# A two-layer hybrid kernel: branch outputs turned in place, and a ring of four weight slots instead of three

## The chip, the cores and the metric

The kernel runs on one core of a Trainium2 chip. The metric is device time in microseconds (us) of one execution; three runs of the kernel before took 2916.49 to 2918.86 us, median 2918.79. The engines are TensorE (PE in the profile; PEld is its weight load), VectorE (DVE), ScalarE (ACT), GpSimd (POOL) and SyncE (SP, which here only issues DMAs).

## The reference, cut to what matters

Two layers (`DEPTH = 2`) run over 256 context tokens and 256 latent tokens of width 1024, all in float32. The second layer needs only the latent tokens' output.

```python
for l in range(DEPTH):
    x, ctx = trunk_layer(x, ctx, ..., need_ctx=(l < DEPTH - 1))

def trunk_layer(...):
    mod = split(silu(c) @ w_mod + b_mod)              # 6 x 1024 columns, for latent and context
    p   = split_proj(modulate(x, ...) @ w_in)         # all projections, merge gates (3 x 1024) among them
    y_gla = gla_branch(p)                             # gated linear attention, 512 wide
    y_att = attn_branch(p)                            # windowed softmax attention, 512 wide
    y_ssd = ssd_branch(p)                             # state-space branch, 1024 wide
    g = sigmoid(p['merge'] + gate_b)
    merged = g[0] * (y_gla @ w_br_a) + g[1] * (y_att @ w_br_b) + g[2] * (y_ssd @ w_br_c)
    x = x + gate1 * (merged @ w_out)
    return x + gate2 * moe_ffn(modulate(x, ...))      # 16 experts, top 2, w1/w3/w2 of 1024 x 1024
```

## The kernel before, in words

The five engines each have an instruction stream written out in program order (`pe_layer`, `act_layer`, `dve_layer`, `pool_layer`, and for SP `sp_stream`, `sp_experts`, `sp_rest`); semaphores alone couple them. Tokens are held as four tiles of 128 (`TT = 4`; layer 1's outputs need tiles 2 and 3 only). One large SBUF tile, `arena`, is cut by hand into regions that are used again for one tensor after another; `xb` (the rows of x) also serves as scratch between its uses.

Weights outside the experts pass through `ring`: `RING` slots of 2 MB (8 x 512 columns of float32 on 128 partitions). `plan()` lists the blocks in the order in which PE uses them and gives block n slot n mod RING. `sp_stream` issues the load of block n once PE has finished the last group that reads block n - RING; each load is one DMA of up to 2048 KB. The order of blocks in layer 0 is mod 0 to 3, xbc 0, mod 4, 5, xbc 1, mod 6, 7, xbc 2, mod 8, 9, dt, mod 10, 11, qk, gates, v, attq, attkv, z 0, z 1, the merge gates' first block, r, the other five blocks of merge gates, and then, with the next layer's mod blocks in between: a0, mod 0, 1, a1, mod 2, 3, b0, mod 4, 5, b1, mod 6, 7, c0, c1, out 0, out 1, mod 8 to 11. Here a, b and c are the halves of `w_br_a`, `w_br_b` and `w_br_c`; a and b blocks have 1024 KB. Only after the last of these does SP go on to `sp_experts`, which loads the first expert's slots 0 and 1 when all tiles of x are updated, and the others after the first gather of tokens.

A PE group (`pe_group`, L862 and for mod blocks L822) is eight matmuls (four for a and b products) into one of two PSUM banks in turn; it waits for its block to land and for the bank of the group before last to be read out. Mod groups are read out by DVE (`keep_mod`, L1985), and so are products.

The 24 gate groups of a layer (kind `gate`, index (j, i) for branch j and 128 columns i) are fillers: `gla_gates` and `gates_at` place them between steps of the GLA branch (places `ready`, `last`, `kv`, `scores`), in the preparation of attention (`prep`), half a group at a time in the attention loop (`loop`), and behind it (`end`). ACT reads each out through a tanh into the place that `gate_home` names.

Then `pe_turn_y` transposes the three branch outputs (`ys` 1024 wide, `yg` and `att` 512 wide, tokens on partitions), and ACT and DVE copy each turned 128 x 512 piece from PSUM into `yT`, a region of 8192 columns with features on partitions and the 512 tokens of a feature block side by side. The products read `yT` as moving operand (128 x 512; 128 x 256 in layer 1), and DVE multiplies by the gate and adds into `merged`. POOL loads x again into `xb` and the modulation rows into `gate_bc` during this stage (wait at L734 to L739), stores x and the normed rows at its end (L745, L748), and, after DVE's routing, scatters token numbers (`tok_scratch<-tok_id`, L759), reads the list back (L764) and gathers the first expert's rows (L771). PE's expert stage starts on that gather.

Of the kernel before, what the change touches and what calls it, by code (L numbers as in the profile page):

```python
# [12 lines left out]
P = 128  # L13
D = 1024
KO = D // P
# [69 lines left out]

COLS = {"norm1": (0, 8), "norm2": (8, 8), "conv_w": (16, 60), "conv_b": (76, 12), "gate_b": (88, 24)}
NCOLS = 112
RING = 3
SLOT_W = 512
EARLY = 8  # L90
NSTREAM = 2
# [14 lines left out]

def gla_gates(l):

    return ({"ready": 0, "last": 1, "kv": 1, "scores": 1, "prep": (1, 1)} if l < NL - 1 else
            {"ready": 1, "last": 2, "kv": 2, "scores": 2, "prep": (2, 1)})  # L110


def gates_at(l, place):

    at = 0
    for name, n in gla_gates(l).items():
        for part, m in enumerate(n if isinstance(n, tuple) else (n,)):
            if place == ((name, part) if isinstance(n, tuple) else name):
                return [divmod(g, KO) for g in range(at, at + m)]
            at += m  # L120
    if place == "loop":
        return [divmod(g, KO) for g in range(at, 3 * KO - 1)]
    return [divmod(3 * KO - 1, KO)]


def z_order(l, tiles, step):
# [5 lines left out]
def plan_layer(l):  # L132


    tiles = list(range(TT)) if l < NL - 1 else [2, 3]
    out = []

    def add(kind, indices, owner=l):
        out.extend((kind, index, owner) for index in indices)

    def mods(numbers):
        if l == 0:
            add("mod", numbers)
    mods(range(FIRST_MODS))
    for b in range(3):
        add("xbc", range(b * 4, b * 4 + 4))
        mods(late_mods(b))
    add("dt", range(TT))
    mods(late_mods(3))
    add("qk", range(4))  # L150
    add("gates", [0])
    add("v", range(TT))
    add("attq", tiles)
    add("attkv", range(TT))
    add("z", z_order(l, tiles, 0))
    add("gate", gates_at(l, "ready"))
    for step in range(1, TT):
        add("z", z_order(l, tiles, step))
    for place in ("last", "kv", "scores"):
        add("gate", gates_at(l, place))  # L160
    add("r", tiles)
    for place in (("prep", 0), ("prep", 1), "loop", "end"):
        add("gate", gates_at(l, place))
    for j in range(3):
        for half in range(2):
            add("prod", [(j, half * 4 + i) for i in range(4)])

            if l < NL - 1:
# [64 lines left out]
def build(nc, I, out):  # L233
    loads, groups, find = plan()
    with ExitStack() as ctx:
# [26 lines left out]
        tok_id = sb("tok_id", [P, TT], U32)  # L262
        zero_idx = sb("zero_idx", [P, NE + XTRA + 1], U32)
        extra = sb("extra", [P, 16], I32)
        arena = sb("arena", [P, 26624])
        ps = ctx.enter_context(nc.psum_tensor("ps", [P, 8, 512], F32))


# [43 lines left out]
        bcT = region(14336, 4, TOK)  # L312
        b_tm = region(16384, TT, 256)
        TMP = 17408
        MERGED = 22528
        xn = region(TMP, TT, D)
        junk = region(TMP + 4096, D)

# [40 lines left out]
        kT2 = region(16384, 2, TOK)  # L359
        pb = [region(17408 + i * 512, 512) for i in range(2)]  # L360
        pT = [region(18432 + i * 512, 4, P) for i in range(2)]
        rope = [[region(at, 640), region(at + 640, 640)] for at in (MERGED + 5 * TOK, 8192)]
        kdup = region(4096, TT, 2, 2, 64)
        squares = region(19456, 512)
        ass = sm(TT, 10)
        nmax = sm(TT * 8)
        rsum = sm(TT * 8)

        yT = region(14336, 16, TOK)
        merged = region(MERGED, KO, TOK)  # L370
        gate_e = [region(4096 + i * 512, 512) for i in range(2)]
        gate_bc = region(8192, 2, D)

        def gate_home(l, j, i):

            if j == 0:
                a, b = span_of(l)
                return merged[:, i, a:b]
            if l == NL - 1:
                return merged[:, i, 0:256] if j == 1 else region(i * 256, 256)  # L380
            if j == 1:
                return gg[:, i, :] if i < 4 else region((i - 4) * TOK, TOK)
            return region(2048 + i * TOK, TOK) if i < 6 else att[:, :, 512 + (i - 6) * P:512 + (i - 5) * P]

        def shaped(ap, like):
            return ap if len(like.shape) == 2 else view(ap, TT, P)
# [270 lines left out]
        def pool_layer(pool, link, l):  # L657
# [68 lines left out]
                bias_load(pool, l + 1)  # L726
            if l:
                pool.wait_ge(s("xd_saved", l), count("xd_saved", l, 16 * TT))
            else:

                pool.wait_ge(s("merge_acc", 0), count("merge_acc", 0, 4))
            for t in tiles:
                if l == 0:
                    src = (I["ctx"][0] if t < 2 else I["x"][0])[(t % 2) * P:(t % 2 + 1) * P, :]  # L734
# [70 lines left out]
        def pe_group(pe, l, kind, index, part=None):  # L805
# [12 lines left out]
            if kind == "mod":  # L818

                for k in range(KO):  # L820
                    for j, q in enumerate(QUARTERS):
                        ins = pe.matmul(ps[q, g["bank"], 0:P], cond[:, k, :], w[:, k, j * P:(j + 1) * P],  # L822
                                        start=(k == 0), stop=(k == KO - 1))
                ins.then_inc(stream_full, 1)
                return
            elif kind in ("xbc", "qk"):
                i = index % 4
                if not for_outputs(kind, index):
                    a, b = 0, TOK
                dst = ps[:, g["bank"], 0:b - a]  # L830
                left, right = lambda k: w[:, k, i * P:(i + 1) * P], lambda k: hT[:, k, a:b]
            elif kind == "gates":

                for k in range(KO):
                    for d in range(2):
                        for half in range(2):
                            lo = 32 * (2 * d + half)
                            ins = pe.matmul(ps[lo:lo + 16, g["bank"], 0:CTX], w[:, k, d * 16:(d + 1) * 16],
                                            hT[:, k, half * CTX:(half + 1) * CTX], start=(k == 0), stop=(k == KO - 1))
                ins.then_inc(stream_full, 1)  # L840
                return
            elif kind in ("dt", "v", "attq", "attkv", "z", "r"):
                t = index[1] if kind == "z" else index
                n_cols = {"dt": 32, "attkv": 256}.get(kind, 512)
                dst = ps[:, g["bank"], 0:n_cols]
                left, right = lambda k: hT[:, k, t * P:(t + 1) * P], lambda k: w[:, k, 0:n_cols]
            elif kind == "gate":
                i = index[1] % 4
                dst = ps[:, g["bank"], 0:b - a]
                left, right = lambda k: w[:, k, i * P:(i + 1) * P], lambda k: hT[:, k, a:b]  # L850
            elif kind == "prod":
                j, i = index[0], index[1] % 4
                row = (0, 4, 8)[j]
                ks = (4, 4, 8)[j]
                dst = ps[:, g["bank"], 0:b - a]
                left, right = lambda k: w[:, k, i * P:(i + 1) * P], lambda k: yT[:, row + k, a:b]
            else:
                t = index[1]
                dst = ps[:, g["bank"], :]
                left, right = lambda k: merged[:, k, t * P:(t + 1) * P], lambda k: w[:, k, :]  # L860
# [112 lines left out]
        def pe_gla(pe, l):  # L973
# [11 lines left out]
                    pe_group(pe, l, "gate", index)  # L985
            for _, index in z_groups(l, 0):
                pe_group(pe, l, "z", index)
            fill("ready")
            pe.wait_ge(s("g_ready", l), count("g_ready", l, 1))

            def running(t):
# [138 lines left out]

        def y_source(t, c):
            if c < 2:
                return ys[:, t, c * 512:(c + 1) * 512], 8 + 4 * c
            if c == 2:
                return yg[:, t, :], 0
            return att[:, t, 0:512], 4

        def pe_turn_y(pe, l):
            tiles = tiles_of(l)
            pe.wait_ge(s("branches_final", l), count("branches_final", l, 1))  # L1140
            for n in range(4 * len(tiles)):
                src, _ = y_source(*y_part(l, n))
                if n == 3 * len(tiles):
                    pe.wait_ge(s("o_done", l), count("o_done", l, len(tiles)))
                if n >= 4:
# [264 lines left out]
        def act_layer(act, l):  # L1410
# [59 lines left out]
            rms(act, ass[:, t0:, 0:8], ass[:, t0:, 0:8], HD).then_inc(s("ar_ready", l), 1)  # L1470
            act.wait_ge(s("neg_ready", l), count("neg_ready", l, 1))
            act_z(act, l, 0)
            act_gates(act, l, "ready")
            for t in range(TT):
                act.wait_ge(s("b_done", l), count("b_done", l, t + 1))
                act.activation(eb[:, 0], eb[:, 0], ACT.Exp)
# [74 lines left out]
            act.wait_ge(s("o_full", l), count("o_full", l, 8 * n_t))  # L1551
            act_gates(act, l, "end")
            for n in range(0, 4 * n_t, 2):
                t, c = y_part(l, n)
                _, f = y_source(t, c)
                act.wait_ge(s("yt_full", l), count("yt_full", l, n + 1))
                act.activation(yT[:, f:f + 4, t * P:(t + 1) * P], view(ps[:, 4 + n % 4, :], 4, P), ACT.Copy)\
                    .then_inc(s("yt_act", l), 1)
            for n, t in enumerate(tiles):
                act.wait_ge(s("x_tile", l), count("x_tile", l, n + 1))  # L1560
# [223 lines left out]
        def dve_gla(dve, link, l):  # L1784
            tiles = tiles_of(l)

            def att_prep(t):
# [3 lines left out]
                if t >= 2:  # L1791
                    cos = view(K("cos"), 2, 64)[:, t - 2, :]
                    sin = view(K("sin"), 2, 2, 2, 16)[:, t - 2]
                    rt, ru = rope[l]
                    r3 = view(rt[:, 0:n * 64], n, 64)
                    link(dve.tensor_tensor(r3, x3, bc_mid(cos, n), ALU.mult))

# [16 lines left out]
            for t in range(TT):  # L1814
                lo, n = heads(l, t)
                x3 = view(att[:, t, lo * 64:640], n, 64)
                r3 = view(rope[l][0][:, 0:n * 64], n, 64)
# [115 lines left out]
        def dve_merge(dve, link, l):  # L1933
            tiles = tiles_of(l)
            for n in range(1, 4 * len(tiles), 2):
                t, c = y_part(l, n)
                _, f = y_source(t, c)
                dve.wait_ge(s("yt_full", l), count("yt_full", l, n + 1))
                dve.tensor_copy(yT[:, f:f + 4, t * P:(t + 1) * P], view(ps[:, 4 + n % 4, :], 4, P))\
                    .then_inc(s("yt_dve", l), 1)  # L1940
            a, b = span_of(l)
            w = b - a
# [310 lines left out]
```

## Time and profile before

| | |
|---|---|
| three runs | 2916.49, 2918.79, 2918.86 us |
| the profiled execution | 2917.48 us, of which the span of instructions is 2915.7 us |
| mean granted clock of PE | 0.942 of full speed |
| busy | PE 2631.5 us (90%), DVE 693.4 (24%), ACT 454.9 (16%), POOL 199.8 (7%) |
| instructions on PE | 27098 matmuls |
| moved by DMA | 633.54 MB, mean 217 GB/s |
| chain that ended last | PE 80%, DMA 6%, DVE 6%, issue 5%, ACT 2% |

The profile cuts the span into 40 slices of 73 us:

```profile
PE   4898889999989969999999929998999689999995
PEclk7989999999999879999999959999999789999998
DMA  8431011011173279999999750211314299999994
```

Each digit is a tenth of full. Layer 0 up to its experts fills the first 14 slices, its experts the slices to the 23rd; layer 1 begins in the 24th, and its experts are the last eight. In the expert stages PE and the DMA engines are both busy at nine tenths or more; in between, DMA is busy at a tenth to three tenths while PE is busy at eight or nine tenths.

### The profile page before, as it was taken

Reading aid. Unit: us, or ns where it says so; the run is one execution under the profiler, and the core shown is the slowest. Engines: PE = TensorE matmul, PEld = TensorE weight load, DVE = VectorE, ACT = ScalarE, POOL = GpSimd, SP = SyncE. Lnnn points to the kernel's source line nnn. Section 1 sums busy time; section 2 is a strip of 40 time slices with the busy share of each in tenths; the row PEclk is TensorE's granted clock in tenths of the full one; section 3 lists DMA queues with packets and bytes.
Section 4 is the critical chain, followed back from the end, with each engine's and each line's share of the span. In section 5 each row is a group of like instructions: output and inputs, shape, how many; then the busy total and the mean of one; then the engine's idle time right before and its main releaser. Section 6 shows DMA issues by size and latency. Waiting matters only on the chain.

```text
span 2915.7 us, 59274 instructions
## 1 busy us (share of the span) xinstructions
PE 2631.5 (90%) x27098; PEld 1601.1 (55%) x27098; DVE 693.4 (24%) x1420; ACT 454.9 (16%) x782; POOL 199.8 (7%) x189
## 2 busy tenths in 40 slices
PE   4898889999989969999999929998999689999995
PEld 2455654555544545666666514764778346666663
DVE  2424564211231320000000044346412300000001
ACT  2111113152200200000000022214240100000000
POOL 2002010003000020000000010110020000000000
PEclk7989999999999879999999959999999789999998
DMA  8431011011173279999999750211314299999994
GB/s 311 172 121 44 30 58 58 25 64 42 59 264 140 88 259 409 406 410 400 406 400 395 288 227 31 74 62 54 116 58 173 87 362 411 411 412 398 396 404 163
DMA packets 143217, 633.54 MB, mean 217 GB/s; under 512 B 13696, under 2 KB 28832, under 8 KB 108288
## 3 DMA queue, kind: packets, MB, share of 16 engines
q1 hardware_dynamic: 114832, 575.17, 50.8%
q0 software_dynamic: 13040, 43.36, 4.2%
q10 hardware_dynamic: 15232, 13.38, 1.3%
q8 instruction: 86, 1.41, 0.2%
q14 instruction: 27, 0.22, 0.0%
HBM read 605.00 MB, written 26.86 MB: 217 GB/s over the span
## 4 chain that ended last, share of the span: by engine, by line
PE 80%; DMA 6%; DVE 6%; issue 5%; ACT 2%; POOL 1%; ACTq 0%; POOLq 0%; DVEq 0%; SPq 0%
PE ps L862 33%; PE ps L1206 22%; PE ps L1231 11%; DMA arena<-in_w 2%; PE ps L1086 1%; PE ps L923 1%; PE ps L909 1%; PE ps L1190 1%; DMA ring<-in_w_mod 1%; PE ps L1110 1%; PE ps L1053 1%; PE ps L1219 1%; DVE hT L1635 1%; DMA ring<-in_w_in 1%; DMA arena<-y_scratch,slot_idx 1%
## 5 line engine op out<-in xcount | busy, mean ns | idle before, releaser
L1206 PE MATMUL ps<-arena,hT 128*32 128x256 f32 x13056 | 718.9, 382 | 6.2 <-DMA arena<-in_w 4.0
L1206 PEld LDWEIGHTS ps<-arena,hT 128*32 128x32 f32 x13056 | 420.3, 111 | 293.2 <-issue 7.8
L862 PE MATMUL ps<-hT,ring 128*128 128x512 f32 (+1 forms) x1280 | 482.8, 530 | 17.0 <-DMA ring<-in_w_in 10.9
L862 PEld LDWEIGHTS ps<-hT,ring 128*128 128x128 f32 x1280 | 244.5, 194 | 214.9 <-issue 183.3
L862 PE MATMUL ps<-ring,hT 128*128 128x512 f32 (+2 forms) x768 | 284.0, 528 | 3.0 <-DVE arena L1985 1.7
L2109 DVE TENSOR_TENSOR hT<-ps,arena 128x768 f32<-128x768 f32 x34 | 32.6, 958 | 1049.4 <-ACT arena L1585 1049.4
L862 PEld LDWEIGHTS ps<-ring,hT 128*128 128x128 f32 x768 | 145.4, 210 | 125.8 <-issue 122.2
L1231 PE MATMUL ps<-arena,hT 128*32 128x256 f32 x3264 | 187.2, 386 | 8.0 <-ACT hT L1589 8.0
L1231 PE MATMUL ps<-xb,hT 128*32 128x256 f32 x3264 | 182.3, 379 | 0.0
L862 PE MATMUL ps<-arena,ring 128*128 128x512 f32 (+1 forms) x512 | 171.3, 496 | 9.7 <-DMA ring<-in_w_br_b 3.7
L1231 PEld LDWEIGHTS ps<-arena,hT 128*32 128x32 f32 x3264 | 104.2, 111 | 78.0 <-issue 12.4
L1231 PEld LDWEIGHTS ps<-xb,hT 128*32 128x32 f32 x3264 | 106.0, 110 | 70.1
L862 PEld LDWEIGHTS ps<-arena,ring 128*128 128x128 f32 x512 | 98.5, 193 | 79.8 <-issue 61.8
L1585 ACT ACTIVATE arena<-ps 128x768 f32<-128x768 f32 x34 | 27.6, 811 | 590.3 <-PE ps L1206 590.2
L771 POOL DMA_INDIRECT hT<-h_scratch,tok_idx x36 | 32.7, 909 | 1045.9 <-PE ps L1190 985.2
L822 PE MATMUL ps<-ring,cond 128*2 128x128 f32 x1536 | 56.9, 316 | 42.9 <-DMA ring<-in_w_mod 38.7
L1914 DVE TENSOR_REDUCE small<-ps 128x1 f32<-128x512 f32 (+1 forms) x48 | 28.9, 603 | 269.4 <-PE ps L1089 178.4
L862 PE MATMUL ps<-ring,arena 128*128 128x512 f32 x192 | 83.3, 593 | 3.1 <-issue 1.8
L1575 ACT ACTIVATE arena<-ps 128x768 f32<-128x768 f32 x34 | 27.6, 812 | 369.9 <-PE ps L1231 369.9
L1381 ACT ACTIVATE arena<-ps 128x512 f32<-128x512 f32 (+1 forms) x54 | 29.7, 550 | 351.0 <-PE ps L862 351.0
L873 PE MATMUL ps<-consts,arena 128*128 128x128 f32 x112 | 22.2, 367 | 63.4 <-DVE arena L1628 49.5
L1190 PE MATMUL ps<-consts,hT 96*128 96x96 f32 x288 | 41.5, 289 | 37.6 <-DMA hT<-h_scratch,tok_idx 37.6
(290 smaller groups left out, 2197.5 us busy)
## 6 DMA issues: line engine op xcount, KB each, us to landing
arena<-in_w SPq DMA_DIRECT2D x170, 2048.0 KB, 10.3
xb<-in_w SPq DMA_DIRECT2D x34, 2048.0 KB, 10.6
ring<-in_w_in SPq DMA_DIRECT2D x30, 2048.0 KB, 8.0
ring<-in_w_mod SPq DMA_DIRECT2D x24, 2048.0 KB, 12.6
y_scratch<-arena ACTq DMA_DIRECT2D x136, 96.0 KB, 7.7
ring<-in_w_br_c SPq DMA_DIRECT2D x4, 2048.0 KB, 9.6
ring<-in_w_out SPq DMA_DIRECT2D x4, 2048.0 KB, 9.1
ring<-in_w_br_a SPq DMA_DIRECT2D x4, 1024.0 KB, 5.2
```

Of the source, the lines that this page charges most:

```text
L771: pool.indirect_dma_start(xg[0:CAP, :], None, h_dram, bass.IndirectOffsetOnAxis(ap=idx, axis=0))\
L822: ins = pe.matmul(ps[q, g["bank"], 0:P], cond[:, k, :], w[:, k, j * P:(j + 1) * P], start=(k == 0), stop=(k == KO - 1))
L862: ins = pe.matmul(dst, left(k), right(k), start=(k == 0), stop=(k == ks - 1))
L909: ins = pe.matmul(ps[:, SPREAD[kq % 3], i * P:(i + 1) * P], da[:, t, h:h + 1].to_broadcast([P, P]), tri[d], start=True, stop=True)
L923: ins = pe.matmul(ps[:, 5 + h // 8, (h % 8) * SP:(h % 8 + 1) * SP], mm[kq % 2][:, i * P:(i + 1) * P], xw[q % 2][d][:, h * SP:(h + 1) * SP] ...
L1053: ins = pe.matmul(dst, a, b, start=(n == 0), stop=(n == len(terms) - 1))
L1086: ins = pe.matmul(ps[:, 4 + n % 2, 0:w], a, kT2[lo:lo + 64, h // 4, 0:w], start=True, stop=(t < 2), skip_group_check=True)
L1190: ins = pe.transpose(ps[:, k // 4, (k % 4) * CAP:(k % 4 + 1) * CAP], xg[0:CAP, k::KO], ident[0:CAP, 0:CAP])
L1206: ins = pe.matmul(ps[32 * q:32 * q + 32, 2 + g, m * 256:(m + 1) * 256], xT[:, k, g * 32:(g + 1) * 32], ex_slot[slot][:, kk, q * 256:(q + 1 ...
L1231: ins = pe.matmul(ps[32 * q:32 * q + 32, 5 + g // 2, (g % 2) * 256:(g % 2 + 1) * 256], hidT[:, g * 2 + odd, q_in * 32:(q_in + 1) * 32], ex ...
L1381: act.activation(dst, ps[:, bank, 0:w], ACT.Copy, scale=scale).then_inc(free["act"], 1)
L2109: dve.tensor_tensor(hid, ps[:, 2:2 + NG32, 256:512], silu_h, ALU.mult).then_inc(s("hid_ready", l), 1)
```

## The change

`RING` is 4. The space comes from `arena`, which shrinks from 26624 to 22528 columns: `yT` is gone. The evacuations behind `pe_turn_y` write each turned piece over the piece it was read from, and a product reads its moving operand from `ys`, `att` or `yg` as a block of 128 columns out of each token tile, strided by 1024, 768 or 512 columns. `merged` moves to the columns of the GLA branch's q, k and v, `gate_bc` to those of `yg`, and the rotary embedding's scratch to columns 0 to 1279. As gates of branch 0 live in `merged`, they can't be made before GLA has ended: `gate_sequence` puts gates of branch 1 first, the place `ready` is dropped, and layer 0 keeps four gates for `end`. POOL's reload of x and `gate_bc` now waits for four accumulations of the merge in both layers.

```diff
-RING = 3
+RING = 4
 def gla_gates(l):
-    return ({"ready": 0, "last": 1, "kv": 1, "scores": 1, "prep": (1, 1)} if l < NL - 1 else
-            {"ready": 1, "last": 2, "kv": 2, "scores": 2, "prep": (2, 1)})
+    return ({"last": 1, "kv": 1, "scores": 1, "prep": (1, 0)} if l < NL - 1 else
+            {"last": 2, "kv": 2, "scores": 2, "prep": (1, 1)})
+def gate_sequence(l):
+    early = KO // 2 if l < NL - 1 else KO
+    return ([(1, i) for i in range(early)] + [(0, i) for i in range(KO)] + [(1, i) for i in range(early, KO)]
+            + [(2, i) for i in range(KO)])
 def gates_at(l, place):
...
-    if place == "loop":
-        return [divmod(g, KO) for g in range(at, 3 * KO - 1)]
-    return [divmod(3 * KO - 1, KO)]
+    behind = 4 if l < NL - 1 else 1
+    return every[at:-behind] if place == "loop" else every[-behind:]
...
-        arena = sb("arena", [P, 26624])
+        arena = sb("arena", [P, 22528])
...
-        yT = region(14336, 16, TOK)
-        merged = region(MERGED, KO, TOK)
+        merged = region(0, KO, TOK)
-        gate_bc = region(8192, 2, D)
+        gate_bc = region(12288, 2, D)
...
-            else:
-                pool.wait_ge(s("merge_acc", 0), count("merge_acc", 0, 4))
+            pool.wait_ge(s("merge_acc", l), count("merge_acc", l, 4))
...
-                row = (0, 4, 8)[j]
+                turned = (yg, att, ys)[j]
                 ks = (4, 4, 8)[j]
-                dst = ps[:, g["bank"], 0:b - a]
-                left, right = lambda k: w[:, k, i * P:(i + 1) * P], lambda k: yT[:, row + k, a:b]
+                dst = view(ps[:, g["bank"], 0:b - a], (b - a) // P, P)
+                left, right = lambda k: w[:, k, i * P:(i + 1) * P], lambda k: turned[:, a // P:, k * P:(k + 1) * P]
...
-                act.activation(yT[:, f:f + 4, t * P:(t + 1) * P], view(ps[:, 4 + n % 4, :], 4, P), ACT.Copy)\
+                act.activation(y_source(*y_part(l, n)), ps[:, 4 + n % 4, :], ACT.Copy)\
```

PE's instructions in layer 1 around the first step of GLA. L997 (L1003 after) is the running sum of the decay gates, which waits for DVE's step `g_ready`; the 128x256 group is the gate of place `ready`. Before:

```order
L980 MATMUL ps<-gate_w,arena 128x256 x7
L862 MATMUL ps<-ring,hT 128x512 [waits free_act,landed2]
L862 MATMUL ps<-ring,hT 128x512 x7
L862 MATMUL ps<-hT,ring 128x256 [waits free_act,landed0]
L862 MATMUL ps<-hT,ring 128x256 x7
L997 MATMUL ps<-consts,xb 128x128 [waits dve_step]
```

After:

```order
L987 MATMUL ps<-gate_w,arena 128x256 x7
L869 MATMUL ps<-ring,hT 128x512 [waits free_act,landed3]
L869 MATMUL ps<-ring,hT 128x512 x7
L1003 MATMUL ps<-consts,xb 128x128 [waits dve_step]
L1003 MATMUL ps<-consts,xb 128x128 x7
```

The gate group between the z group and the running sum is gone.

PE's instructions in layer 0 at the preparation of attention: L1070 and L1072 (L1076 and L1078 after) transpose q and k of one token tile, L1086 (L1092) is the first score. Before:

```order
L1072 MATMUL ps<-consts,arena 128x128 x2
L862 MATMUL ps<-hT,ring 128x512 [waits free_act,landed1]
L862 MATMUL ps<-hT,ring 128x512 x7
L1070 MATMUL ps<-consts,arena 128x128 [waits qk_turned,att_prep]
L1070 MATMUL ps<-consts,arena 128x128 x3
```

After:

```order
L1078 MATMUL ps<-consts,arena 128x128 x2
L1076 MATMUL ps<-consts,arena 128x128 [waits qk_turned,att_prep]
L1076 MATMUL ps<-consts,arena 128x128 x3
L1078 MATMUL ps<-consts,arena 128x128 x2
L1092 MATMUL ps<-arena 128x256 [waits gy_done,qk_turned]
```

The gate group between the second and the third tile's transposes is gone; it is issued behind the attention loop now.

## Rows read from the trace of the kernel before

**Rows 1.** Waits, all of the span: engine line <- releaser: us in total, times, longest.

```profile
PE ps L822 <- DMA ring<-in_w_mod: 38.7, 7, 13.5
PE ps L862 <- DMA ring<-in_w_in: 10.9, 3, 5.0
PE ps L862 <- DMA ring<-in_w_br_b: 3.7, 2, 2.1
PE ps L862 <- DMA ring<-in_w_br_c: 2.7, 1, 2.7
```

**Rows 2.** Timeline, 87 to 107 us: start, us, engine line [idle before <-releaser].

```profile
87.14 0.37 SPq L545 DMA_DIRECT2D ring<-in_w_in  x1
87.47 3.68 PE L822 MATMUL ps<-ring,cond 128*2 128x128 f32 x128
91.44 2.40 DVE L1985 TENSOR_TENSOR arena<-ps,arena 2x128 f32<-2x128 f32 x8
96.11 10.04 PE L862 MATMUL ps<-hT,ring 128*128 128x512 f32 x16 [4.97 <-DMA ring<-in_w_in]
...
106.42 7.03 PE L862 MATMUL ps<-hT,ring 128*128 128x512 f32 x16
```

**Rows 3.** Timeline, PE at xbc block 2 and at the qk block.

```profile
136.11 8.82 PE L862 MATMUL ps<-hT,ring 128*128 128x512 f32 x16 [4.00 <-DMA ring<-in_w_in]
...
193.60 29.43 PE L862 MATMUL ps<-hT,ring 128*128 128x512 f32 x64 [1.92 <-DMA ring<-in_w_in]
```

**Rows 4.** Timeline of PE, layer 0's merge, and one window: PE, PEld, DVE, ACT, POOL, clock, DMA share, GB/s.

```profile
815.46 14.00 PE L862 MATMUL ps<-arena,ring 128*128 128x512 f32 x32 [1.64 <-DMA ring<-in_w_br_a]
...
835.20 15.70 PE L862 MATMUL ps<-arena,ring 128*128 128x512 f32 x32 [2.13 <-DMA ring<-in_w_br_b]
...
856.06 14.00 PE L862 MATMUL ps<-arena,ring 128*128 128x512 f32 x32 [1.56 <-DMA ring<-in_w_br_b]
870.51 1.93 PE L822 MATMUL ps<-ring,cond 128*2 128x128 f32 x64 [0.45 <-DMA ring<-in_w_mod]
875.81 2.69 PE L822 MATMUL ps<-ring,cond 128*2 128x128 f32 x64 [3.38 <-DMA ring<-in_w_mod]
881.19 58.09 PE L862 MATMUL ps<-arena,ring 128*128 128x512 f32 x128 [2.69 <-DMA ring<-in_w_br_c]
...
852.00:889.00 37.00, 28.93 (x264) 15.00 (x257) 10.56 (x25) 0.00 (x0) 3.21 (x6) 0.86 1.04 386
```

**Rows 5.** Layer 0's routing: timeline of SP, POOL's wait, scatter's landing; then both in layer 1.

```profile
999.87 32.13 SPq L545 DMA_DIRECT2D ring<-in_w_mod  x2
1032.04 35.22 SPq L561 DMA_DIRECT2D arena<-in_w  x4
...
POOL tok_idx L764 <- DMA tok_scratch<-tok_id,slot_idx: 11.3, 1, 11.3
...
tok_scratch<-tok_id,slot_idx POOLq DMA_INDIRECT x8, 10.1
...
POOL tok_idx L764 <- DMA tok_scratch<-tok_id,slot_idx: 3.8, 1, 3.8
...
tok_scratch<-tok_id,slot_idx POOLq DMA_INDIRECT x4, 3.0
```

**Rows 6.** Timeline of PE, layer 1, ahead of the first running sum of GLA.

```profile
1989.93 8.63 PE L862 MATMUL ps<-ring,hT 128*128 128x512 f32 x16
1998.39 3.62 PE L862 MATMUL ps<-hT,ring 128*128 128x256 f32 x16
2003.34 2.05 PE L997 MATMUL ps<-consts,xb 128*128 128x128 f32 x16 [1.33 <-DVE xb L1827]
```

**Rows 7.** Timeline of PE, layer 0, the first score of attention.

```profile
587.43 0.70 PE L1086 MATMUL ps<-arena 64*128 64x256 f32 x2 [1.07 <-ACT arena L1503]
```

**Rows 8.** Timeline of PE: turning the outputs in layer 0, and all products of layer 1.

```profile
788.26 7.15 PE L1149 MATMUL ps<-consts,arena 128*128 128x128 f32 x64
...
2205.05 55.49 PE L862 MATMUL ps<-arena,ring 128*128 128x256 f32 x256 [0.83 <-ACT arena L1557]
```

More of the change, by code:

```diff
@@ L107, in gla_gates @@
 def gla_gates(l):
-    return ({"ready": 0, "last": 1, "kv": 1, "scores": 1, "prep": (1, 1)} if l < NL - 1 else
-            {"ready": 1, "last": 2, "kv": 2, "scores": 2, "prep": (2, 1)})
+    return ({"last": 1, "kv": 1, "scores": 1, "prep": (1, 0)} if l < NL - 1 else
[4 more added lines that the diff above has]
+            + [(2, i) for i in range(KO)])
 def gates_at(l, place):
-    at = 0
+    at, every = 0, gate_sequence(l)
     for name, n in gla_gates(l).items():
@@ L118, in gates_at @@
             if place == ((name, part) if isinstance(n, tuple) else name):
-                return [divmod(g, KO) for g in range(at, at + m)]
+                return every[at:at + m]
             at += m
-    if place == "loop":
-        return [divmod(g, KO) for g in range(at, 3 * KO - 1)]
-    return [divmod(3 * KO - 1, KO)]
+    behind = 4 if l < NL - 1 else 1
+    return every[at:-behind] if place == "loop" else every[-behind:]
 def z_order(l, tiles, step):
@@ L155, in plan_layer @@
     add("z", z_order(l, tiles, 0))
-    add("gate", gates_at(l, "ready"))
     for step in range(1, TT):
@@ L314, in build @@
         TMP = 17408
-        MERGED = 22528
         xn = region(TMP, TT, D)
@@ L361, in build @@
         pT = [region(18432 + i * 512, 4, P) for i in range(2)]
-        rope = [[region(at, 640), region(at + 640, 640)] for at in (MERGED + 5 * TOK, 8192)]
+        rt, ru = region(0, 640), region(640, 640)
+        att_squares = region(14336, 640)
         kdup = region(4096, TT, 2, 2, 64)
@@ L367, in build @@
         rsum = sm(TT * 8)
-        yT = region(14336, 16, TOK)
-        merged = region(MERGED, KO, TOK)
+        merged = region(0, KO, TOK)
         gate_e = [region(4096 + i * 512, 512) for i in range(2)]
-        gate_bc = region(8192, 2, D)
+        gate_bc = region(12288, 2, D)
         def gate_home(l, j, i):
+            a, b = span_of(l)
             if j == 0:
-                a, b = span_of(l)
                 return merged[:, i, a:b]
             if l == NL - 1:
-                return merged[:, i, 0:256] if j == 1 else region(i * 256, 256)
+                return gg.rearrange("p a b -> p (a b)")[:, i * 256:(i + 1) * 256] if j == 1 else region(19968 + i * 256, 256)
             if j == 1:
-                return gg[:, i, :] if i < 4 else region((i - 4) * TOK, TOK)
-            return region(2048 + i * TOK, TOK) if i < 6 else att[:, :, 512 + (i - 6) * P:512 + (i - 5) * P]
+                return gg[:, i, :] if i < 4 else region((4096, 4608, 19968, 20480)[i - 4], TOK)
+            if i < 3:
+                return region(20992 + i * TOK, TOK)
+            if i < 5:
+                return att[:, :, 512 + (i - 3) * P:512 + (i - 2) * P]
+            return region(14336 + (i - 5) * TOK, TOK)
         def shaped(ap, like):
@@ L987, in pe_gla @@
                 pe_group(pe, l, "z", index)
-            fill("ready")
             pe.wait_ge(s("g_ready", l), count("g_ready", l, 1))
@@ L1132, in y_source @@
             if c < 2:
[L1133 to L1136, printed above, removed]
+                return ys[:, t, c * 512:(c + 1) * 512]
+            return yg[:, t, :] if c == 2 else att[:, t, 0:512]
         def pe_turn_y(pe, l):
@@ L1141, in pe_turn_y @@
             for n in range(4 * len(tiles)):
-                src, _ = y_source(*y_part(l, n))
+                src = y_source(*y_part(l, n))
                 if n == 3 * len(tiles):
@@ L1472, in act_layer @@
             act_z(act, l, 0)
-            act_gates(act, l, "ready")
             for t in range(TT):
@@ L1553, in act_layer @@
             for n in range(0, 4 * n_t, 2):
-                t, c = y_part(l, n)
-                _, f = y_source(t, c)
                 act.wait_ge(s("yt_full", l), count("yt_full", l, n + 1))
-                act.activation(yT[:, f:f + 4, t * P:(t + 1) * P], view(ps[:, 4 + n % 4, :], 4, P), ACT.Copy)\
+                act.activation(y_source(*y_part(l, n)), ps[:, 4 + n % 4, :], ACT.Copy)\
                     .then_inc(s("yt_act", l), 1)
@@ L1793, in att_prep @@
                     sin = view(K("sin"), 2, 2, 2, 16)[:, t - 2]
-                    rt, ru = rope[l]
                     r3 = view(rt[:, 0:n * 64], n, 64)
@@ L1816, in dve_gla @@
                 x3 = view(att[:, t, lo * 64:640], n, 64)
-                r3 = view(rope[l][0][:, 0:n * 64], n, 64)
+                r3 = view(att_squares[:, 0:n * 64], n, 64)
                 link(dve.tensor_tensor(r3, x3, x3, ALU.mult))
@@ L1935, in dve_merge @@
             for n in range(1, 4 * len(tiles), 2):
-                t, c = y_part(l, n)
-                _, f = y_source(t, c)
                 dve.wait_ge(s("yt_full", l), count("yt_full", l, n + 1))
-                dve.tensor_copy(yT[:, f:f + 4, t * P:(t + 1) * P], view(ps[:, 4 + n % 4, :], 4, P))\
+                dve.tensor_copy(y_source(*y_part(l, n)), ps[:, 4 + n % 4, :])\
                     .then_inc(s("yt_dve", l), 1)
```

## The prediction

> **What bounds the kernel.** I read the page first: PE is busy for 90% of the span and carries 80% of the chain that ended last, so outside the experts a microsecond is won only where PE stands still or runs at its lower clock. Then PE's waits [rows 1]: four kinds come from ring loads. The 38.7 us on mod blocks hold the first load of all (13.5) and three more of the start; the 10.9 us are three waits in layer 0's projections; br_b and br_c belong to layer 0's merge. None lies in layer 1. Last the timelines around these waits [rows 2 to 5], for what PE would meet once a load is early. In the expert stages PE and DMA are both full; the ring isn't used there, and the change doesn't touch them.
>
> **Start, nothing.** The fourth load is issued at once instead of after mod 0. But on SP's queue it stood behind mods 1 and 2, which were still arriving, so its landing doesn't move. I count 0.
>
> **Projections of layer 0, 12.5 us.** Xbc 1 is issued at 87.14, when xbc 0 ends, and only two short mod groups (3.68 us) cover its 9 us of landing [rows 2]. With four slots it is issued when mod 3 ends, 46 us earlier, and is there. What is late next is PSUM: the first xbc 1 group needs the bank of mod 4, which DVE reads out in four of its eight instructions from 91.44, so by 91.44 + 1.2 = 92.7. PE starts at 92.7 instead of 96.11: 3.4 us. The group then took 10.04 us against 7.03 one group later: it began at 1.2 GHz after a gap of 5 us. After a gap of 1.6 the products kept 2.4 GHz twice (14.00 after 1.64 and 1.56) and lost it at 2.13 (15.70) [rows 4]; the new gap is 1.6, so I take these 3.0 too. Xbc 2 repeats the pattern with the same DVE work: 4.00 of wait becomes 1.6, 2.4 us, and 8.82 - 7.03 = 1.8 of clock [rows 3]. The qk block's wait of 1.92 goes [rows 3]; its slow start stays, as the small dt matmuls ahead of it are unchanged. 3.4 + 3.0 + 2.4 + 1.8 + 1.9 = 12.5. Bounds: 7.7 without the clock, 14.5 if qk's clock (29.43 for 64 against 4 x 6.9) comes as well.
>
> **Merge of layer 0, 8.8 us.** Without load waits, a0 starts at 796.2 and each 1024 KB block takes 13.9, each mod pair 3.7: c0 would be wanted at 796.2 + 4 x 17.6 = 866.6 instead of 881.19 [rows 4]. a1 to b1 are issued a block earlier and land in time. c0 doesn't: mod 6 waits for b0's end at 845.4, and behind it come mod 7, c0 and, from POOL's queue, six loads of 512 KB (x again and gate_bc, released by the same products). That is 9.4 MB at the 386 GB/s of this stretch [rows 4], 24.4 us, and some 2.6 from last byte to PE (136.1 - 128.1 at xbc 2, less 2.1 MB at that rate): 872.4. Gain 881.2 - 872.4 = 8.8, c's slow start (58.09 against 56) kept. Bounds: 7, if the collision is worse, and 16.6 = 14.6 + 2.0, if it isn't there.
>
> **Routing of layer 0, 7.5 us.** This is off the ring's own waits. Mod 11 was issued only when mod 8 had been used, and SP's loads of the first expert's slots stood behind it, at 1032.04 [rows 5]. So 6 MB ran beside POOL's scatter of token numbers, which took a median 10.1 us to land, and POOL waited 11.3 before it could read the list, with PE waiting for the gather. In layer 1, where the expert slots had landed before the scatter, it is 3.0 and 3.8. After the change mod 11 is issued when out 1 ends, near 1000, the expert slots right behind, and with x's store they are 8.4 MB from 999.9 on, landed by 1024, before the time at which they began. Gain 11.3 - 3.8 = 7.5. Bounds 0 (eight scatters against layer 1's four may be what costs) and 8. The expert stage behind it only moves earlier: all its further loads start on the gather.
>
> **Moved gates, a cost of 6.0 us.** Layer 1's `ready` gate (3.62 busy, 3.45 from start to start, as a busy time contains the last matmul's pipelined end of some 0.16) lay ahead of a wait for DVE [rows 6]. Gone from there it saves nothing, since g_ready doesn't move, and in the loop, where PE has no waits, it costs 3.45. The gap grows from 1.3 to 4.8 us, the size after which PE fell to 1.2 GHz at 96 and 136 us: up to 1.75 (8.63 against 6.88 is such a start). Together 5.2; bounds 3.4 and 7. The gate taken from `prep` in layer 1 ran without a wait behind it and does so in the loop: 0. Layer 0's second `prep` gate covered ACT's copies of q and k; without it the third tile waits for the first one's copies, 0.8 us beside the 1.07 that stands there now [rows 7]; bounds 0.3 and 1.2. Its four gates at the end add no work, and the scores, turns and values of the two loop steps that lose a filler have their operands a step earlier: 0.
>
> **The rest, 0.** Turned pieces are as large as before and go where they came from; 64 transposes and their copies (7.15 us) stay [rows 8]. Layer 1's reload of x starts some 20 us later, at the twelfth product, and is needed 40 us after that, behind the merge. The strided moving operand appears in no row. From the favourable side it is free; the nearest row, 128-column matmuls of 0.112 us in the turning, makes four of them 0.447 against 0.437 for a product: 2.6 us for 256 in layer 0, 1.7 for layer 1's. I take 0 and keep 4.3 as the near bound.
>
> The Trainium skill (Advanced Engine Details and Errata, Memory Cachelines) says that a non-contiguous access pattern in PSUM slows matmuls significantly, and that SBUF wants accesses to stay within a cacheline. The new PSUM view is four blocks that lie side by side, and the SBUF runs are 128 floats, so by the rule the sum stays; were the views counted as broken up, it would be the rival below. No run here shows it yet.
>
> **Sum.** 12.5 + 8.8 + 7.5 - 5.2 - 0.8 = 22.8 us off the profiled execution's 2917.5: 2894.7. The median of the runs is 1.3 higher, so I say 2895.
>
> **Rivals.**
> Slower: the strided operand is read at half rate. Place: the products, 56 + 56 us in layer 0 (128 matmuls of 0.437 twice) and 55.5 in layer 1 [rows 4, 8], 167 in all. Price 167, so 3062; it decides from 22.8 / 167 = 14% of slowing on. For it: nothing in the trace reads so. Against: each run is as long as a transpose's operand, which streams at 0.112. 5%.
> The routing gives nothing: the scatter is slow because there are eight of them. 2902.5. For it: half as many in layer 1. Against: DMA was full in the one and idle in the other. 11%. By the Trainium skill (DMA: Bandwidth & Descriptors, Queues, rings and completion order) a DMA engine takes turns between queues packet by packet; then a few small writes would wait little for 6 MB beside them, which speaks for this rival; the 10.1 against 3.0 speaks the other way, and I go by the rows.
> The clock isn't kept at xbc 1 and 2, since the new 1.6 us gaps are near the 2.1 that lost it: 4.8 less, 2899.5. 14%.
> No collision at c0, because POOL's loads take a small share: 7.8 more, 2887. 12%.
> The ring brings under 6 us, as each wait moves to DVE's read-out of mod groups: that needs all gaps to be refilled, while in the merge DVE has read the first mod out 0.4 us before PE asks. 2912. 5%.
> The forecast itself 53%.
>
> **How the numbers follow.** Best ends: 14.5 + 16.6 + 8 - 3.4 - 0.3 = 35.4, 2882. Worst of the known ones: 7.7 + 7 + 0 - 7 - 1.2 = 6.5, 2911; two of them together are rare, with the operand's 4.3 I stop at 2908. Range 2882 to 2908. A measurement of this kernel can tell 0.2% (5.8 us) from no change. Faster by more: the forecast and three rivals, 0.90; within: 0.05; slower: 0.05.
>
> **What would show it.** Right: no wait of L862 (now L869) on w_in; xbc 1 starting near 92.7 behind a DVE wait of 1.6; 14.0 us for each a and b block; one wait on br_c of some 5 us; POOL's wait for the scatter near 4; in layer 1 a wait of some 5 on g_ready; products at 437 ns. Wrong: products above 450 ns, a scatter still at 11, or PE waiting in the attention loop.

## The result, and the profile after

Five runs of the changed kernel took 2885.53 to 2890.75 us, median 2887.91, beside five of the kernel before with median 2918.61: a ratio of 0.9895, 95% interval 0.9881 to 0.9908. That is 30.7 us or 1.05% faster; 2895 was predicted, with a range of 2882 to 2908. The profiled execution took 2888.91 us, of which the span is 2887.1 (2915.7 before, so 28.6 less). PE is busy for 2623.5 us (2631.5 before).

PE's waits in the changed kernel (engine line <- releaser: us in total, times, longest):

```profile
PE ps L829 <- DMA ring<-in_w_mod: 29.6, 5, 13.1
...
PE ps L869 <- DVE arena L1983: 5.1, 3, 1.7
...
PE ps L1003 <- DVE xb L1827: 4.9, 1, 4.9
...
PE ps L869 <- DMA ring<-in_w_br_c: 2.0, 1, 2.0
PE ps L1092 <- ACT arena L1506: 2.0, 2, 1.1
```

Against [rows 1]: the waits on w_in and w_br_b are gone, and so is the 1.64 on w_br_a [rows 4]. Two short waits on DVE stand in place of two of those on w_in (the third of the row, 1.74 ahead of the dt group, was there before as well). One wait on w_br_c is left, and layer 1's wait ahead of the running sum (L1003, which is L997 before) has grown from 1.33 [rows 6] to 4.9.

To see where the 28.6 us went, I take seven points that both programs have, and the end, and subtract their times, so that each stage stands by itself: the first xbc group; the first 128x128 matmul behind the 32 columns of the block `gates` (L838, now L845; 230.51 before, 218.49 after); the first transpose of the branch outputs; the first out group; the turning of the first gathered rows (L1190, now L1194); layer 1's first gate_w matmul; its first product.

| stage, us | before | after | gain | predicted |
|---|---|---|---|---|
| to the first xbc group | 56.90 | 55.49 | 1.4 | 0 |
| projections, up to `gates` | 173.61 | 163.00 | 10.6 | 12.5 |
| branches, attention | 557.75 | 557.95 | -0.2 | -0.8 |
| turning and merge | 152.87 | 143.19 | 9.7 | 8.8 |
| out, norm, routing | 125.43 | 115.74 | 9.7 | 7.5 |
| experts, layer 1's start | 917.91 | 917.19 | 0.7 | 0 |
| layer 1, gate_w to products | 220.58 | 223.77 | -3.2 | -5.2 |
| products to the end | 710.65 | 710.77 | -0.1 | 0 |

The timeline of PE in the changed kernel, projections (start, us, engine line, in brackets the idle time before it and its releaser; the trace has two entries for each float32 matmul of the program, so a group of eight is x16):

```profile
86.13 3.67 PE L829 MATMUL ps<-ring,cond 128*2 128x128 f32 x128
91.42 7.11 PE L869 MATMUL ps<-hT,ring 128*128 128x512 f32 x16 [1.61 <-DVE arena L1983]
...
126.23 7.11 PE L869 MATMUL ps<-hT,ring 128*128 128x512 f32 x16 [1.74 <-DVE arena L1983]
...
180.01 27.73 PE L869 MATMUL ps<-hT,ring 128*128 128x512 f32 x64
...
213.15 5.41 PE L845 MATMUL ps<-hT,ring 128*16 128x256 f32 x64
```

Both xbc blocks wait 1.6 to 1.7 us for DVE instead of 4 to 5 for their load [rows 2, 3], and both first groups take 7.11 where 10.04 and 8.82 stood: the clock stayed. The qk block came without a wait and faster than before (27.73 for 29.43). But the block `gates` behind it (L845) now ran at the lower clock, 5.41 for 3.65 before.

And the merge of layer 0:

```profile
837.00 14.00 PE L869 MATMUL ps<-arena,ring 128*128 128x512 f32 x32
850.93 1.93 PE L829 MATMUL ps<-ring,cond 128*2 128x128 f32 x64
855.50 3.35 PE L829 MATMUL ps<-ring,cond 128*2 128x128 f32 x64 [2.64 <-DMA ring<-in_w_mod]
860.89 56.90 PE L869 MATMUL ps<-arena,ring 128*128 128x512 f32 x128 [2.04 <-DMA ring<-in_w_br_c]
919.63 27.70 PE L869 MATMUL ps<-ring,arena 128*128 128x512 f32 x64 [1.84 <-issue]
```

Against [rows 4], the a and b blocks (14.00 for 32 entries, 437 ns each, as before) and the mod groups between them follow each other without a gap; mod 7 and c0 still wait for their loads.

### The profile page after: what moved, and what is told of

Its sections match the earlier page's. It is cut to its first block, busy times and chain, and to the rows that moved or that the text cites. A ratio compares the mean times of both kernels' runs of the same rounds, so it can differ in the third digit from the quotient of the medians.

```text
span 2887.1 us, 59275 instructions
## 1 busy us (share of the span) xinstructions
PE 2623.5 (91%) x27098; PEld 1600.0 (55%) x27098; DVE 692.4 (24%) x1420; ACT 454.8 (16%) x782; POOL 199.6 (7%) x189
## 4 chain that ended last, share of the span: by engine, by line
PE 81%; DVE 6%; DMA 5%; issue 5%; ACT 1%; POOL 1%; SPq 0%; ACTq 0%; POOLq 0%; DVEq 0%
PE ps L869 33%; PE ps L1210 22%; PE ps L1235 11%; DMA arena<-in_w 2%; PE ps L1092 1%; PE ps L930 1%; PE ps L916 1%; PE ps L1194 1%; PE ps L1116 1%; DMA ring<-in_w_mod 1%; PE ps L1059 1%; PE ps L1223 1%; DVE hT L1636 1%; DMA ring<-in_w_br_c 1%; DMA arena<-y_scratch,slot_idx 1%
## 5 line engine op out<-in xcount | busy, mean ns | idle before, releaser
L869 PE MATMUL ps<-hT,ring 128*128 128x512 f32 (+1 forms) x1280 | 475.3, 524 | 9.7 <-DVE hT L1636 6.4
L1235 PEld LDWEIGHTS ps<-arena,hT 128*32 128x32 f32 x3264 | 104.0, 111 | 78.2 <-issue 12.5
L1194 PE MATMUL ps<-consts,hT 96*128 96x96 f32 x288 | 41.5, 289 | 36.2 <-DMA hT<-h_scratch,tok_idx 36.2
## 6 DMA issues: line engine op xcount, KB each, us to landing
ring<-in_w_mod SPq DMA_DIRECT2D x24, 2048.0 KB, 11.3
ring<-in_w_br_c SPq DMA_DIRECT2D x4, 2048.0 KB, 11.8
```

Of the source, the lines that this page charges most:

```text
L869: ins = pe.matmul(dst, left(k), right(k), start=(k == 0), stop=(k == ks - 1))
L1194: ins = pe.transpose(ps[:, k // 4, (k % 4) * CAP:(k % 4 + 1) * CAP], xg[0:CAP, k::KO], ident[0:CAP, 0:CAP])
L1235: ins = pe.matmul(ps[32 * q:32 * q + 32, 5 + g // 2, (g % 2) * 256:(g % 2 + 1) * 256], hidT[:, g * 2 + odd, q_in * 32:(q_in + 1) * 32], ex ...
```

## The experiments

**E1: three slots, all else as changed.**

```
-RING = 4
+RING = 3
```

> The changed kernel with three ring slots: turning in place, strided operand and moved gates stay. Theory (the gain is the fourth slot's, the moved gates cost what layer 1's trace shows): the waits on w_in, w_br_a, w_br_b return with before's sizes (10.9 us in 3), c0 starts some 20 us later than in the changed kernel against the start, POOL's wait for the scatter is 11 again; time = 2918.6 + 3.1 (layer 1) - 0.2 (layer 0's prep) = 2921.5, range 2920 to 2923. The prediction's own working: gates 6.0, so 2924.6. Rival (turning in place or the moved reload brings the gain, not the slots): under 2905. The first xbc group tells whether the 1.4 us at the start hang on the ring (then 56.9) or on chance (55.5).

Measured 2919.84 us, ratio to before 1.0009 (1.0000 to 1.0019), 2.7 us above the kernel before, whose median beside these runs was 2917.12. That is the forecast difference of 2.9, though the time itself lies 0.2 below the stated range. The waits were back:

```profile
PE ps L869 <- DMA ring<-in_w_in: 10.7, 3, 5.0
...
PE ps L1003 <- DVE xb L1827: 4.8, 1, 4.8
...
PE ps L869 <- DMA ring<-in_w_br_b: 4.2, 2, 2.6
...
PE ps L869 <- DMA ring<-in_w_br_c: 2.6, 1, 2.6
...
PE ps L869 <- DMA ring<-in_w_br_a: 1.6, 1, 1.6
```

Its stages are before's within 0.3 us up to the out groups (projections 173.38, branches 557.78, turning and merge 153.12), and layer 1 is the changed kernel's 223.77. So the gain is the fourth slot's; turning in place and the new addresses bring and cost nothing that shows, and the moved gates cost the 3.2 us of layer 1, as this run's theory had it and not the 6.0 of the prediction. In one point it missed: POOL's wait for the scatter, in layer 0, was 9.5 and not 11.

**E2: POOL's reload in layer 0 after c0.**

```
-            pool.wait_ge(s("merge_acc", l), count("merge_acc", l, 4))
+            pool.wait_ge(s("merge_acc", l), count("merge_acc", l, 4 if l else 12))
```

> The changed kernel, but in layer 0 POOL loads x again and gate_bc after the 12th accumulation of the merge (c0's end), not the 4th (b0's end). Theory (3 MB of POOL's loads collide with mod 6, mod 7 and c0): the waits of 2.64 on mod 7 and 2.04 on c0 go, c's first groups run at the full clock (56.0 for 56.9), so 4.7 to 5.6 us off: 2888 - 5 = 2883, c0 10.0 us after b1's end at the latest, no new wait on x at the end of the merge. Rival 1 (SP's own 6 MB behind b0's end are what is late, POOL's loads take a small share): waits stay above 3 us together, 2887. Rival 2 (x comes too late for the first out tile, or POOL's loads now hit out 0): a wait of over 5 us at the merge's end, 2890 or more.

Measured 2881.99 us, ratio to before 0.9881 (0.9865 to 0.9898). The timeline of PE there:

```profile
842.14 14.00 PE L869 MATMUL ps<-arena,ring 128*128 128x512 f32 x32
856.08 3.67 PE L829 MATMUL ps<-ring,cond 128*2 128x128 f32 x128
859.68 55.20 PE L869 MATMUL ps<-arena,ring 128*128 128x512 f32 x128
916.72 27.70 PE L869 MATMUL ps<-ring,arena 128*128 128x512 f32 x64 [1.84 <-issue]
```

Both waits are gone, and no new one stands ahead of the out groups. Turning and merge took 135.13 us against 143.19, so the collision was worth 8.1 us, more than the 4.7 to 5.6 expected here: I had left out that mod 7 ran mostly at the lower clock behind its gap (mod 6 and 7 took 1.93 + 3.35 for 3.67, 1.6 us; from 855 to 860 us the changed kernel's granted clock was 0.66) and that all of c lost 1.7 (56.90 for 55.20). With 2.64 and 2.04 of wait that is 8.0. The medians differ by 5.9, or by 4.4 when each is taken against the kernel before that ran beside it, and the intervals of the two ratios overlap. So what shows the 8 us is the stage: 135.13 here and in E4, against 143.2 to 143.8 in the four comparable traces with the early reload (the changed kernel's, E3, E6, E8). This run's profiled execution lost 3.4 us in the branches (561.35; between 400 and 500 us the granted clock was 0.93, and 0.98 in the changed kernel's), as E6's did too without the edit.

**E3: layer 1's gate back ahead of the running sum.** Gate (1, 0) of layer 1 gets a home in columns of `ys` that belong to tile 0, which layer 1 doesn't use.

```
-            {"last": 2, "kv": 2, "scores": 2, "prep": (1, 1)})
+            {"ready": 1, "last": 2, "kv": 2, "scores": 2, "prep": (1, 1)})
...
+            if l == NL - 1 and (j, i) == (1, 0):
+                return region(8192, 256)
...
+            if l:
+                fill("ready")
             pe.wait_ge(s("g_ready", l), count("g_ready", l, 1))
```

> The changed kernel with layer 1's gate group back ahead of the first running sum of GLA (its home is 256 columns of the rows of tile 0, which layer 1 does not use; the rotary scratch of layer 1 moves for it). Theory from the trace of the changed kernel: PE's wait of 4.86 for g_ready goes back to 1.3, and the loop has one group fewer: 3.1 to 3.45 us less, 2888 - 3.3 = 2884.7; the slow clock behind the gap (running sum 3.53 for 2.05) was hidden, as the next z group had waited 1.22 for ACT anyway. The prediction's working (gap costs the clock too): 5.2 less, 2882.8. Rival (the gate's read-out by ACT there delays eb): 2888 or more.

Measured 2883.78 us, ratio to before 0.9893 (0.9877 to 0.9910). Stage for stage it is the theory: gate_w to products took 220.58 us, to the hundredth what it took before the change. First this run's timeline, then the changed kernel's:

```profile
1957.30 8.62 PE L873 MATMUL ps<-ring,hT 128*128 128x512 f32 x16
1965.76 3.62 PE L873 MATMUL ps<-hT,ring 128*128 128x256 f32 x16
1970.71 2.05 PE L1009 MATMUL ps<-consts,xb 128*128 128x128 f32 x16 [1.34 <-DVE xb L1836]
1973.98 7.11 PE L873 MATMUL ps<-ring,hT 128*128 128x512 f32 x16 [1.22 <-ACT arena L1399]
```

```profile
1958.10 8.55 PE L869 MATMUL ps<-ring,hT 128*128 128x512 f32 x16
1971.51 3.53 PE L1003 MATMUL ps<-consts,xb 128*128 128x128 f32 x16 [4.86 <-DVE xb L1827]
1974.87 7.03 PE L869 MATMUL ps<-ring,hT 128*128 128x512 f32 x16
```

With the gap of 4.86 the running sum does run at the lower clock, 3.53 for 2.05. But behind it stood a wait of 1.22 for ACT, and that wait is what shrank: from the sum's start to the next z group it is 3.27 with the gate and 3.36 without.

**E4: both.** The edits of E2 and E3 together.

> The changed kernel with both edits: POOL's reload of layer 0 after the 12th accumulation, and layer 1's gate back ahead of the running sum. They lie in different stages, so the theory is the sum: 5 + 3.3 off, 2888 - 8.3 = 2879.7, faster than both kernels. Rival (PE's clock gives one of them back later, as it did behind qk): 2883 to 2885.

Measured 2877.62 us (2875.73 to 2879.87), ratio to before 0.9873 (0.9857 to 0.9890). Turning and merge took 135.13, layer 1's stage 220.67: each edit brought in company what it brought alone, and this version is 39.5 us faster than the kernel before (median 2917.12 beside these runs). Than the changed kernel it is 8.8 us faster when each is taken against the kernel before beside it, 10.3 by the medians alone.

**E5: the kernel before, expert loads held until the scatter has landed.**

```
             sp.wait_ge(s("x_tile", l), count("x_tile", l, len(tiles_of(l))))
+            if l == 0:
+                sp.wait_ge(s("tok_put", l), count("tok_put", l, 16 * 2 * TT))
             load(0, 0)
```

> The kernel before (three ring slots) with one wait more: in layer 0 SP loads the first expert's slots 0 and 1 (4 MB) only once the eight scatters of token numbers have landed. Mod 11's 2 MB still lie in front of the scatter. Theory (the scatter is late because 4 MB of expert weights run beside it): POOL's wait for the scatter falls from 11.3 to between 1.5 and 3.8, the gather-turn on PE comes 7.5 to 9.8 us earlier against the first out tile; the slots land some 13 us after the scatter, so the first expert starts 13 + POOL's list and gather, no later than before: time 2917 - 5 to -9 = 2908 to 2912. Rival (eight scatters instead of layer 1's four are the reason): the wait stays above 9, 2917 or more.

Measured 2918.64 us, ratio 1.0000 (0.9990 to 1.0009). POOL's waits in layer 0's routing, 1000 to 1070 us:

```profile
POOL hT L773 <- DMA tok_idx<-tok_scratch: 9.7, 1, 9.7
POOL tok_scratch L761 <- DVE extra L2088: 5.2, 1, 5.2
...
POOL tok_idx L766 <- DMA tok_scratch<-tok_id,slot_idx: 2.4, 1, 2.4
```

The scatter's wait fell from 11.3 to 2.4, as the theory said, with the same eight scatters: the rival on their number has fallen. But the 5 to 9 us that I expected were not won. The 4 MB now ran beside the read-back of the list, 10 KB, whose wait rose from 3.6 to 9.7, and the gather behind it took 1.7 us longer from its issue to PE's first use (1061.10 to 1066.96, before 1062.35 to 1066.56). So 8.9 won and 7.8 lost leave about 1 in the stage, 124.41 for 125.43. In these two kernels the loss fell on whichever small transfer ran beside the weights.

**E6: the changed kernel, expert loads held until the scatter begins.**

```
+            if l == 0:
+                sp.wait_ge(s("route_ready", l), count("route_ready", l, 1))
             load(0, 0)
```

> The changed kernel with one wait more: in layer 0 SP loads the first expert's slots 0 and 1 (4 MB) only when DVE's routing is done, so that they run beside the scatter as in the kernel before. Theory (loads beside the scatter): POOL's wait for the scatter rises from 1.5 to 7 or more (11.3 before, where mod 11's 2 MB ran there as well), 2888 + 5.5 to 10 = 2893 to 2898. Rival (the scatter was late for another reason that went with the change): it stays at 1.5 to 4 and 2888 to 2890.

Measured 2900.81 us, ratio to before 0.9931 (0.9915 to 0.9948). POOL's waits, first here and then in the changed kernel:

```profile
POOL tok_idx L773 <- DMA tok_scratch<-tok_id,slot_idx: 7.1, 1, 7.1
...
POOL hT L780 <- DMA tok_idx<-tok_scratch: 3.3, 1, 3.3
```

```profile
POOL hT L778 <- DMA tok_idx<-tok_scratch: 3.3, 1, 3.3
...
POOL tok_idx L771 <- DMA tok_scratch<-tok_id,slot_idx: 1.5, 1, 1.5
```

With 4 MB beside the scatter the wait is 7.1 for 1.5, its landing 8.6 us for 3.1 in the median, and the stage 121.27 us for 115.74: 5.5 us, the low end of what was expected. The median is 12.9 us above the changed kernel's, outside the 2893 to 2898 expected and more than this stage explains; the profiled execution differs by 12.4, of which 1.4 lie ahead of the first xbc group and 3.4 in the branches, both stages that the edit can't reach, and the rest in small parts behind. I count only the 5.5 as shown; where the other 7 come from stays open.

**E7 and E8: what the address pattern costs.** E7 reads the moving operand with the token tile innermost, so that each element lies 2 to 4 KB from its neighbour; E8 keeps the blocks of 128 but writes PSUM with a stride of four elements (two in layer 1).

```
-                dst = view(ps[:, g["bank"], 0:b - a], (b - a) // P, P)
-                ... turned[:, a // P:, k * P:(k + 1) * P]
+E7              dst = view(ps[:, g["bank"], 0:b - a], P, (b - a) // P)
+E7              ... turned[:, a // P:, k * P:(k + 1) * P].rearrange("p t c -> p c t")
+E8              dst = ps[:, g["bank"], 0:b - a].rearrange("p (c t) -> p t c", t=(b - a) // P)
```

> The changed kernel, but the products read their moving operand with the token tile as the innermost index: 128 x 4 elements, each element 2 to 4 KB from the one before it (128 x 2 in layer 1), and PSUM is written in a row. The tokens of the merge come out in another order, so the result is another one; only the time of the products is read. Theory (the moving operand's address pattern costs nothing at all): 437 ns for 128x512, as in blocks. Rival (the pattern is free only as long as its runs are long, and the prediction's 5% rival would have come true with short ones): 500 ns or more. By the Trainium skill (Advanced Engine Details and Errata, Memory Cachelines) an SBUF access that leaves its cacheline each time pays a penalty, which speaks for the rival.

> The changed kernel with the same moving operand in blocks of 128, but the products write PSUM with a stride of four elements (two in layer 1) instead of in a row. Tokens of the merge are in another order, so only the time of the products is read. Theory (writes to PSUM are free of their pattern as well): 437 ns for 128x512 and 220 for 128x256. Rival: 500 ns or more; by the Trainium skill (Advanced Engine Details and Errata, Memory Cachelines) a non-contiguous pattern in PSUM slows matmuls significantly, which speaks for it.

PE's products by shape (x count | busy, mean ns of one | idle before), E7, E8 and the changed kernel. The mean of one counts the time in which neighbours overlap twice, so I divide the busy time by the count instead:

```profile
L869 PE MATMUL ps<-arena,ring 128*128 128x512 f32 x256 | 224.7, 1051 | 0.8 <-ACT arena L1558 0.8
...
L869 PE MATMUL ps<-arena,ring 128*128 128x256 f32 x256 | 70.2, 438 | 0.8 <-ACT arena L1558 0.8
```

```profile
L869 PE MATMUL ps<-arena,ring 128*128 128x512 f32 x256 | 112.9, 601 | 3.0 <-DMA ring<-in_w_br_c 2.2 <-ACT arena L1558 0.8
...
L869 PE MATMUL ps<-arena,ring 128*128 128x256 f32 x256 | 55.5, 379 | 0.8 <-ACT arena L1558 0.8
```

```profile
L869 PE MATMUL ps<-arena,ring 128*128 128x512 f32 x256 | 112.9, 601 | 2.9 <-DMA ring<-in_w_br_c 2.0 <-ACT arena L1558 0.8
...
L869 PE MATMUL ps<-arena,ring 128*128 128x256 f32 x256 | 55.5, 379 | 0.8 <-ACT arena L1558 0.8
```

E7, 3007.39 us in one run: 224.7 / 256 = 878 ns for 441 in layer 0, twice the time, where the reading goes round among four distant rows of elements, and 274 for 217 in layer 1, where it goes to and fro between two. It isn't the clock: the granted clock was 0.99 in E7's products of layer 0 (782 to 1020 us) and 1.00 in layer 1's. The theory of this run, 437 ns, has fallen, and its rival came true: the half rate of the prediction's slower rival exists, but for single elements; with runs of 128 elements it is not there. By the Trainium skill (Advanced Engine Details and Errata, Memory Cachelines) an access that leaves its SBUF cacheline each time pays a penalty; by that rule E7 is slow and blocks of 128 aren't, and the traces agree, with 878 against 441 ns.

E8, 2891.27 us in one run: 112.9 and 55.5 us, as without the stride. By the same section a non-contiguous pattern in PSUM slows matmuls significantly; this trace doesn't agree, for float32 results written at a stride of four elements, and the measurement decides.

## Why the prediction was right, and where it was off

The mechanism of the gain held in projections, merge and routing, and the time fell in the range, 7 us below the value. Several terms were mis-sized, and the one for the moved gates had a part of its path wrong.

**Start: right.** The 1.4 us of the profiled execution are chance: the first xbc group starts at 55.49 to 57.30 in the seven four-slot traces (the changed kernel's and those of E2, E3, E4, E6, E7, E8) and at 56.62 to 56.90 in the three with three slots (before, E1, E5).

**Projections: right in every wait, and the profiled execution hides it.** Xbc 1 started 4.69 us earlier than before, of which 1.34 lie ahead of it (the group before it began at 80.07 and 78.73), so 3.35 for the 3.4 predicted; the clock gave 2.9 for 3.0; xbc 2 gave 2.3 and 1.7 for 2.4 and 1.8; qk 2.0 for 1.9. "Its slow start stays" was wrong in this execution: the clock came at qk (1.7) and was gone again behind it, 1.8 at `gates` and 1.5 in the small matmuls ahead of it. E1 shows that this isn't the ring's doing: with three slots its qk block took 27.73 too and its `gates` block 5.13. Of the ten traces only that of the kernel before has the 29.4. Over all traces the stage takes 159.1 to 163.1 us with four slots (seven, mean 161.1) and 173.4 to 174.8 with three (three, mean 173.9): 12.8 us for 12.5 predicted.

**Merge: right.** c0 came at 860.89, with the 11.8 us won ahead of it 872.7 on before's scale, where 872.4 was predicted. The gain was 9.7 for 8.8, since c's blocks also started a little faster (56.90 for 58.09), which I had kept. The delay came as two waits, 2.64 on mod 7 and 2.04 on c0, where one of some 5 on c0 was expected. E2 confirms the cause: without POOL's 3 MB, the 7.8 us of the rival "no collision" appear, as 8.1.

**Routing: right in kind, "Gain 11.3 - 3.8 = 7.5" too small.** The wait fell to 1.5, not to layer 1's 3.8, so the term is 9.8 (stage 9.7). The four-slot traces without E6's edit have 114.6 to 116.0 for the stage, the three-slot ones 124.1 to 125.4. Layer 1 was the wrong comparison for the floor: there 3.7 stayed after the change as well, so its four scatters are no floor for layer 0's eight. E5 and E6 decide against the rival on their number. They also say what the term really is: not a scatter that is slow in itself, but a small transfer beside megabytes of weights, here the scatter or the read-back of the list. By the Trainium skill (DMA: Bandwidth & Descriptors, Queues, rings and completion order) an engine takes turns between queues packet by packet. No run here shows these turns, but the rival's step from them, that a small transfer then waits little, doesn't hold: with the loads beside it the wait for the scatter was 5.6 us longer in E6 than in the changed kernel, and 8.9 longer in the kernel before than in E5.

**Moved gates: the term that failed.** 6.0 us predicted, 3.4 measured in the two stages. "The gap grows from 1.3 to 4.8 us ... up to 1.75" was right about gap and clock and wrong about the path: the slower running sum ran into a wait for ACT of 1.22 that I hadn't counted as cover, and 0.1 of 1.75 was left. The wait stands in the timeline of before, one row below the last of [rows 6]:

```profile
2006.61 7.10 PE L862 MATMUL ps<-ring,hT 128*128 128x512 f32 x16 [1.22 <-ACT arena L1389]
```

What was left of the cost is the gate group itself in the loop. Layer 1's stage lost 3.2 us, which E3 gave back whole. In layer 0, 0.2 (0.0 in E1) stands for the 0.8 at the preparation of attention: third tile and first score together waited 0.40 + 0.96, for 1.07 before.

**The rest: right at 0.** 14.00 us for 32 entries of products is 437 ns before and after.

The steps of the profiled execution sum to 28.6 for 22.8: 1.4 of it chance at the start, -1.9 the clock at the projections, 0.9 merge, 2.2 routing, 2.6 gates, 0.6 the experts' stages of the two layers (0.7 and -0.1). That last is chance as well: layer 0's took 917.1 to 920.0 us in ten traces, with slots of either number.

## What to carry to other kernels

A deeper ring of weights pays where PE stands still at a load and in what stands behind: here 12.8 us at two blocks and a third, 9.7 in the merge, and 9.7 because the last load left the queue before the small transfers of the routing came. Once such waits are gone, look at what other queues start from the same event: releasing 3 MB of uncritical loads two blocks later was worth 8.1 us more in its stage. Before a lost filler is priced with the clock it costs, look one wait further: a wait for another engine right behind it swallows a slow start.

## What the runs showed of the hardware

Small transfers beside 4 MB of weight loads: eight scatters landed in 8.6 us in the median (E6) for 3.1 without them (the changed kernel), and 10 KB were read back in 10.9 us (E5) for 4.7 (the kernel before). A moving operand that takes single float32 elements in turn from four rows 2 to 4 KB apart runs at half rate (878 ns for 441), from two such rows at four fifths (274 ns for 217), in runs of 128 elements at full rate (441 and 217 ns). Writing float32 products to PSUM at a stride of four elements cost nothing (441 ns). Where PE's clock rises or falls around the small matmuls behind the qk block changes from one trace to the next although the instructions there are the same, and the stage differs by up to 4 us (159.1 to 163.1 with four slots), so that a single profiled execution is a poor judge of it; why it changes, these runs leave open.
